# The first feed-forward tiles from un-normed activations, scaled at their eviction, with four smaller moves around them

## The edit

The matmuls of the first four feed-forward units (gate and up of tiles 0 and 1) take X times the norm's gain, without the division by the root mean square; the sum of squares is made behind the first of them, and VectorE multiplies their results by 1/rms on the way out of PSUM. The properly normed XN and its parts are made meanwhile, into other buffers (FXH, FXL), for tile 2 and on. Beside that, the fourth output unit is worked off in two pieces, with a split buffer of its own; the modulation sums get three slots and 3 instead of 4 sums for two feed-forward tiles of layer 0 (27 of the 48 there instead of 36); norms and angles that were made at the start and the end of the feed-forward move to attention steps; inside the feed-forward loop the product goes ahead of the second weight split; and the 32 rope key matmuls go, four at a time, between the units of the recurrence's input.

```diff
 RING = 6
-ADA_FF0 = 2 * (NF - 4)
+ADA_SLOTS = 3
+ADA_FF0 = ADA_SLOTS * (NF - 4) // 2
...
         SC = soft[:, 4 * T:8 * T].rearrange("p (s t) -> p s t", s=4)
...
-        SG = SC
+        SG = SC[:, 0:2, :]
+        GS = SC[:, 2:4, :]
+        US = PR[:, 2:4, :]
+        FXH, FXL = attn_split[:, 2], attn_split[:, 3]
...
+        def fills_wait(u):
+            return u in [at + len(FUSED) - KC + HELD for at in FUSED_AT]
+
         def split_of(u):
+            if fills_wait(u):
+                return wide_splits
             if u % SPLITS < 2:
...
+            for s in range(ADA_SLOTS):
+                gp.dma_start(ada_parts[s], w_ada[s]).then_inc(ada_landed[s], 16)
+            with gp.Fori(1, 48 // ADA_SLOTS) as i:
+                for s in range(ADA_SLOTS):
+                    gp.wait_ge(ada_used, i * ADA_SLOTS + (s + 1 - ADA_SLOTS))
+                    gp.dma_start(ada_parts[s],
+                                 w_ada[bass.ds(i * ADA_SLOTS + s, 1)].rearrange("o p e -> (o p) e")).then_inc(ada_landed[s], 16)
...
                     if c == HELD - 1:
                         group_values(layer, earlier)
                     out_part(bank["wo", c], out_at + c, PAIR_ORDER[EARLY:7])
+                begin(bank["wo", HELD])
+                out_part(bank["wo", HELD], out_at + HELD, PAIR_ORDER[:EARLY], first=True)
                 pe.wait_ge(heads_lo, base + 16)
-                for c in range(HELD):
-                    mm = out_part(bank["wo", c], out_at + c, PAIR_ORDER[7:8], last=True, signal=c > 0)
+                for c in range(HELD + 1):
+                    mm = out_part(bank["wo", c], out_at + c, PAIR_ORDER[7 if c < HELD else EARLY:], last=True, signal=c > 0)
                     mm.then_inc(tile_for["res"], handed(bank["wo", c], "res"))
-                for c in range(HELD, KC):
+                for c in range(HELD + 1, KC):
                     u = out_at + c
                     begin(bank["wo", c])
                     mm = out_part(bank["wo", c], u, PAIR_ORDER, first=True, last=True, signal=True)
                     mm.then_inc(tile_for["res"], handed(bank["wo", c], "res"))
-                keep_busy(3)
-                chunk_sum(7)
-                keep_busy(WARM)
 
...
-                def gate_up(f, par, u, i, waits, fresh=False):
-                    for which, (s, done, bank) in enumerate(((silu_done, gate_ready, par), (ff_ready, up_ready, 2 + par))):
-                        if waits:
-                            pe.wait_ge(s, f + (base - 1))
+
+                def early_gate_up(f, par, u):
+                    for which, done in enumerate((gate_ready, up_ready)):
+                        bank = ff_bank(layer, which, par)
+                        begin(bank)
+                        ready = (xh_ready, xl_ready) if f == 0 and which == 0 else (None, None)
+                        mm = split_T(PS[:, bank, 0:T], u + which, None, XH, XL, *ready)
+                        mm.then_inc(done, 1)
+                        if f == 0 and which == 0:
+                            chunk_sum(7)
+
+                def gate_up(f, par, u, i, fresh=False):
+                    for which, (s, done) in enumerate(((silu_done, gate_ready), (ff_ready, up_ready))):
+                        pe.wait_ge(s, f + (base - 1))
                         ready = (xh_ready, xl_ready) if fresh and which == 0 else (None, None)
-                        mm = split_T(PS[:, bank, 0:T], u + which, i, XH, XL, *ready)
+                        mm = split_T(PS[:, ff_bank(layer, which, par), 0:T], u + which, i, FXH, FXL, *ready)
                         mm.then_inc(done, 1)
...
                 u = LAYER_AT[layer] + PROJ_UNITS[layer]
-                gate_up(0, 0, u, None, False, fresh=True)
-                gate_up(1, 1, u + 2, None, False)
+                early_gate_up(0, 0, u)
+                early_gate_up(1, 1, u + 2)
+                for by in made:
+                    pe.wait_ge(took[by], made[by])
                 down(0, 0, u + 4, None, first=True)
                 u += 5
-
-                with pe.Fori(0, (NF - 2) // 2) as i:
+                for m in range(2):
+                    gate_up(m + 2, m, u + 3 * m, None, fresh=m == 0)
+                    down(m + 1, 1 - m, u + 3 * m + 2, None)
+                u += 6
+
+                with pe.Fori(0, (NF - 4) // 2) as i:
                     for m in range(2):
-                        gate_up(i * 2 + (m + 2), m, u + 3 * m, i, True)
-                        down(i * 2 + (m + 1), 1 - m, u + 3 * m + 2, i)
-                u += 6 * ((NF - 2) // 2)
+                        gate_up(i * 2 + (m + 4), m, u + 3 * m, i)
+                        down(i * 2 + (m + 3), 1 - m, u + 3 * m + 2, i)
+                u += 6 * ((NF - 4) // 2)
                 down(NF - 1, (NF - 1) % 2, u, None, last=True)
...
-            begin(bank["kr", 0])
-            pe.wait_ge(rope_hi, 1)
-            pe.wait_ge(rope_lo, 1)
-            for b in range(NB):
-                at = 2 * b * ROPE
-                for k in range(KC):
-                    pe.matmul(PS[:, bank["kr", 0], at:at + 2 * ROPE].rearrange("p (s e) -> p s e", s=2),
-                              X2H[:, k, b * P:(b + 1) * P], WKR[:, :, k, :],
-                              start=b == 0 and k == 0, stop=False, skip_group_check=True)
-                    mm = pe.matmul(PS[:, bank["kr", 0], at:at + ROPE], X2L[:, k, b * P:(b + 1) * P], WKRH[:, k, :],
-                                   start=False, stop=k == KC - 1, skip_group_check=True)
-            mm.then_inc(tile_for["act"], handed(bank["kr", 0], "act"))
             for c in range(KC):
                 proj(bank["lx", c], LX_AT + c, x2)
+                if c == 0:
+                    pe.wait_ge(rope_hi, 1)
+                    pe.wait_ge(rope_lo, 1)
+                for b in range(NB):
+                    at = 2 * b * ROPE
+                    pe.matmul(PS[:, ROPE_BANK, at:at + 2 * ROPE].rearrange("p (s e) -> p s e", s=2),
+                              X2H[:, c, b * P:(b + 1) * P], WKR[:, :, c, :],
+                              start=b == 0 and c == 0, stop=False, skip_group_check=True)
+                    mm = pe.matmul(PS[:, ROPE_BANK, at:at + ROPE], X2L[:, c, b * P:(b + 1) * P], WKRH[:, c, :],
+                                   start=False, stop=c == KC - 1, skip_group_check=True)
+                if c == KC - 1:
+                    mm.then_inc(tile_for["act"], handed(ROPE_BANK, "act"))
...
-                if u >= SPLITS:
+                if u >= SPLITS and not fills_wait(u):
...
                 group_heads(layer, earliest)
+                split_hi(out_at + HELD)
                 group_turned(layer, earlier)
...
                 early_table(ACT.Sqrt)
                 for c in range(KC):
-                    if 0 < c < KC - 1:
-                        split_hi(out_at + HELD + c)
+                    if c < KC - 2:
+                        split_hi(out_at + HELD + 1 + c)
                     act.wait_ge(x_updated, due(x_updated))
+                    act.activation(XH[:, c, :], X[:, c, :], ACT.Copy, scale=colv(f"norm_ffn{layer}", c)).then_inc(xh_ready, 1)
                     act.activation(SQ[:, c, :], X[:, c, :], ACT.Square).then_inc(residual_squared, 1)
+                split_hi(LAYER_AT[layer] + PROJ_UNITS[layer] + 2)
                 std(7, D)
-                chunks_hi(XH, XN, normed, xh_ready)
 
             def feed_forward(layer):
                 base = NF * layer
...
-                def silu(f, par, waits):
+                def early_silu(f):
+                    act.wait_ge(gate_scaled, 2 * layer + f + 1)
+                    act.activation(SG[:, f, :], GS[:, f, :], ACT.Silu).then_inc(silu_done, 1)
+
+                def silu(f, par):
                     act.wait_ge(gate_ready, f + (base + 1))
-                    if waits:
-                        act.wait_ge(ff_ready, f + (base - 1))
-                    act.activation(SG[:, par, :], PS[:, par, 0:T], ACT.Silu).then_inc(silu_done, 1)
+                    act.wait_ge(ff_ready, f + (base - 1))
+                    act.activation(SG[:, par, :], PS[:, ff_bank(layer, 0, par), 0:T], ACT.Silu).then_inc(silu_done, 1)
 
                 def product_hi(f, par, waits):
                     act.wait_ge(ff_ready, f + (base + 1))
@@ -1220,41 +1252,42 @@
                     act.activation(FH[:, par, :], FA[:, par, :], ACT.Copy).then_inc(fh_ready, 1)
 
                 u = LAYER_AT[layer] + PROJ_UNITS[layer]
+                if layer:
+                    act.activation(WKRH, wkr[:, :, :], ACT.Copy).then_inc(rope_hi, 1)
+                early_table(ACT.Silu)
+                split_hi(u + 3)
+                early_silu(0)
+                chunks_hi(FXH, XN, normed, xh_ready, range(0, 2))
+                split_hi(u + 4)
+                product_hi(0, 0, False)
                 if layer == 0:
                     act.wait_ge(setup_loaded, 16 * 4)
                     act.activation(cs, cs, ACT.Silu).then_inc(c_ready, 1)
-                else:
```

(167 more changed lines are left out.)

16 lines of the change are left out of this document (7 added, 9 removed).

## The computation

```python
def rms_norm(x, g):
    y = xf * lax.rsqrt(jnp.mean(xf * xf, axis=-1, keepdims=True) + RMS_EPS)
    return (y * g).astype(x.dtype)

def first_block(...):                        # D_FF = 2816, D_MODEL = 1024, DEPTH = 2
    for i in range(DEPTH):
        ...
        h = h + heads @ w_out[i]
        hn = rms_norm(h, norm_ffn[i])
        gu = hn @ w_gate_up[i]
        h = h + (jax.nn.silu(gu[..., :D_FF]) * gu[..., D_FF:]) @ w_down[i]
    return rms_norm(h, norm_final)

def second_block(...):
    cs = jax.nn.silu(c)
    mod = cs @ w_ada[l] + b_ada[l]           # 6144 sums of 1024 products
    h = rms_norm_2(x, norm1_g[l]) * (1 + scale1) + shift1
    proj = h @ w_in[l]
    c_q, c_kv, k_rope, lru_x, lru_gate, merge_logits = jnp.split(proj, IN_SPLITS, axis=-1)
    ...
```

## Baseline

| | us |
|---|---|
| time, median of 3 runs | 1598.15 (1597.71 to 1600.4) |
| profiled execution, its own time | 1596.5 |
| its span | 1594.6 |
| TensorE busy in the span | 1441.7 (90%) |
| VectorE busy | 1080.5 (68%) |
| ScalarE busy | 772.7 (48%) |
| GpSimd busy | 512.4 (32%) |

### Profiler output for the unedited kernel

How to read it: one execution, slowest core, us unless ns; L and a number is a source line. 1 busy time by engine, 2 the same in 40 slices (tenths; PEclk the granted TensorE clock), 3 DMA queues, 4 the chain that set the end, 5 groups by cost and what they waited for, 6 DMA issues and landing times.

```text
span 1594.6 us, 24417 instructions
## 1 busy us (share of the span) xinstructions
PE 1441.7 (90%) x8338; PEld 1069.4 (67%) x8338; DVE 1080.5 (68%) x2312; ACT 772.7 (48%) x1773; POOL 512.4 (32%) x573
## 2 busy tenths in 40 slices
PE   9999999999999999999999989988877787777777
PEld 8887999998889999988989855444322232222222
DVE  6657777776667665658797577666666667666644
ACT  6655444456654444456964334444444444444432
POOL 0000011100000000000000077777777767777772
PEclk9999999999999999989999999999999999999999
DMA  8343688874444775544338399999999999999997
GB/s 307 119 133 119 214 288 288 297 255 133 133 139 155 237 248 186 182 139 144 118 119 306 109 346 409 409 409 409 409 409 409 409 410 410 410 409 409 409 410 284
DMA packets 121318, 444.05 MB, mean 278 GB/s; under 512 B 13520, under 2 KB 13664, under 8 KB 120720
## 3 DMA queue, kind: packets, MB, share of 16 engines
q0 software_dynamic: 81632, 297.80, 48.1%
q1 hardware_dynamic: 39168, 142.97, 26.5%
q10 hardware_dynamic: 432, 2.19, 0.4%
HBM read 441.86 MB, written 1.05 MB: 278 GB/s over the span
## 4 chain that ended last, share of the span: by engine, by line
PE 46%; DMA 31%; issue 6%; DVE 6%; POOL 6%; ACT 4%; DVEq 0%; POOLq 0%; ACTq 0%
DMA late<-expert_v,idx 22%; PE PS L579 8%; PE PS L588 8%; PE PS L584 8%; DMA ada<-w_ada 5%; PE PS L1019 5%; DMA attn<-expert_u,idx 4%; POOL late L523 3%; POOL attn L513 3%; PE PS L610 2%; PE PS L994 2%; PE PS L710 2%; PE PS L814 2%; PE PS L818 2%; PE PS L819 2%
## 5 line engine op out<-in xcount | busy, mean ns | idle before, releaser
L1019 PE MATMUL PS<-late,wrg 128*128 128x512 f32 x1024 | 499.0, 616 | 123.0 <-DMA late<-expert_v,idx 107.0
L2051 DVE CUSTOM_DVE_ANT_0 attn<-attn,PS 128x1024 f32<-128x1024 f32 x256 | 312.5, 1221 | 229.2 <-DMA attn<-expert_u,idx 229.1
L1019 PEld LDWEIGHTS PS<-late,wrg 128*128 128x128 f32 x1024 | 177.8, 190 | 430.6 <-DMA late<-expert_v,idx 268.2
L513 POOL DMA_INDIRECT attn<-expert_u,idx x256 | 240.3, 939 | 163.9 <-DVE idx L2035 84.2
L523 POOL DMA_INDIRECT late<-expert_v,idx x256 | 241.6, 944 | 91.1 <-PE PS L1019 47.4
L1471 DVE TENSOR_TENSOR early_splits<-ring,early_splits 128x1024 fp32r<-128x1024 f32 x168 | 205.4, 1223 | 83.1 <-ACT early_splits L1085 79.1
L1085 ACT ACTIVATE early_splits<-ring 128x1024 fp32r<-128x1024 f32 x168 | 177.0, 1054 | 46.7 <-PE PS L579 34.8
L496 POOL DMA_DIRECT2D ada<-w_ada x46 | 24.3, 528 | 545.0 <-DVE mod L1609 545.0
L1409 ACT ACTIVATE gel<-dot 128x1 f32<-128x1 f32 x256 | 51.3, 200 | 275.6 <-DVE dot L2051 275.1
L1417 ACT ACTIVATE wrg<-con,wts 128x128 f32<-128x128 f32 x256 | 102.7, 401 | 24.0 <-ACT wts L1413 1.1
L814 PE MATMUL PS<-product_split,early_splits 128*128 128x256 f32 x344 | 97.8, 284 | 5.1 <-DVE early_splits L1471 5.1
(11 more groups left out here) (350 smaller groups left out, 2514.1 us busy)
## 6 DMA issues: line engine op xcount, KB each, us to landing
ring<-wstream SPq DMA_DIRECT2D x258, 512.0 KB, 4.1
ada<-w_ada POOLq DMA_DIRECT2D x48, 512.0 KB, 4.9
attn<-expert_u,idx POOLq DMA_INDIRECT x256, 17.5
late<-expert_v,idx POOLq DMA_INDIRECT x256, 17.6
late<-wstream SPq DMA_DIRECT2D x4, 512.0 KB, 8.3
con<-const SPq DMA_DIRECT2D x1, 1360.0 KB, 10.9
MEM<-mem_t ACTq DMA_DIRECT2D x1, 1024.0 KB, 4.8
X<-x_t ACTq DMA_DIRECT2D x1, 1024.0 KB, 6.6
```

The source lines that it names most:

```text
L513: gp.indirect_dma_start(UB[i % SLOTS_U], None, expert_u, bass.IndirectOffsetOnAxis(ap=idx[:, n % 3, k:k + 1], axis=0)).then_inc(u_landed[i ...
L1019: mm = pe.matmul(PS[:, 2 * b + g, :], DIAG[:, i % 8, :], VB[i % SLOTS_V][:, g * 512:(g + 1) * 512], start=n % 8 == 0 and k == 0, stop=n % ...
L2051: ve.tensor_tensor_reduce(row, row, H2N[n // 8], 1.0, 0.0, ALU.mult, ALU.add, dot[:, n % 2, k:k + 1]).then_inc(dot_ready, 1)
```

## Forecast, written ahead of the run

TensorE was taken to set the time where the change acts; gains of 11.2 us (early start), 5 (layer 0 stalls), 1.5 (output unit) and 1 (rope keys) made about 18 to 19, taken as 18: 1580 us, range 1573 to 1588.

## On the chip

The kernel now needs 1.5% less time.

The changed kernel takes 1573.56 us (median of 8, 1571.69 to 1575.1) where the kernel before took 1597.96 us in the same rounds (median of 8, 1596.58 to 1600.4): 24.4 us less, a ratio of 0.9846 with a 95% interval of 0.9835 to 0.9857. The profiled execution took 1573.66 us, its span is 1571.8 us. VectorE is busy for 1087.9 us of the span and ScalarE for 779.3, 7 us more than before each. TensorE is busy for 1426.1 us, 15.6 less, and its share stays at 91% (90% before): the constants that it multiplied during the norm, and the first unit that trickled behind them, were counted as busy time.

What follows compares the result with a forecast made beforehand.

Steps and rivals of the forecast that it cites:

- 16.85 us of standstill in the two layers: Gaps at the feed-forward norm, 7.9 us in layer 0 and 8.95 in layer 1, to be covered by four units.
- 5.6 us left over: Both layers at the norm: last residual add, about 1.3 us, plus 1.5 us for late VectorE, in each layer.
- The expected place of the remaining stall: First seven feed-forward units: VectorE, with reciprocal, scalings, lo parts and splits, late for one; 1.5 us allowed per layer.
- the forecast's gap: TensorE's time from last output matmul to second feed-forward unit, less one unit: 7.9 us in layer 0, 8.95 in layer 1.
- the step in the forecast that gave 5 us: Layer 0's feed-forward: VectorE's waits for modulation rows delay its splits; fewer sums and a third slot bring back 5 us.
- the 7.4 us excess of 65 units: Layer 0's other 65 feed-forward units should take 186 us but take 193.3, 7.4 too many.
- A term that the forecast put at nothing: End of layer 1, last residual adds: the prediction names no gain there.
- The divided output unit and the rope keys: Output unit: 1.5 us gained over both layers; rope keys, behind which eight matmuls took 2.06 us instead of 1.1: 1 us.
- All passed on to the gather at the end: The whole gain, about 18 to 19 us, should reach the gather at the kernel's end.
- The feared way to the slower side: Splits for tiles 1 and 2 queue behind the norm; TensorE stalls, then runs at lower clock: 1600 us; slower 0.03.

## Looking back

### Why the prediction was right, and which of its terms were off

The forecast was 1580 us (1573 to 1588) and faster; measured were 1573.56 us, 24.4 us less instead of 18, and only 0.6 us inside the range. The mechanism held, but five sizes were too small, one of them put at nothing, and all erred the same way; that the sum still fell into the range was in part luck.

**The main cause is the early start of the feed-forward.** With the norm put back in front of the first tiles, and all else as changed, the kernel took 1585.22 us, so 11.7 us of the 24.4 are this. The forecast had 16.85 us of standstill in the two layers, 5.6 us left over, 11.2 us net. The net was nearly right; by the traces it is 12.5 us. What was left over: the second unit now begins 0.75 and 0.72 us later than one unit's work (2.86 us) after the last output matmul, and the first tiles lose another 1.3 us in layer 0 and 1.5 in layer 1; 4.3 us together. Most of that loss is the first interval from one down unit to the next, 9.7 and 9.8 us instead of 8.6, because VectorE is late: 0.7 and 0.8 us of it with the lo parts for tile 2's gate, the rest at the down unit of tile 1. The expected place of the remaining stall, VectorE behind the norm chain, was the right one. That the forecast's gap was larger in layer 1 (9.0 us against 7.9) is not a matter of the layer: in each of the three traces with the norm in front of the first tiles, one layer ran part of its first unit at the lower clock and took 1.1 to 1.2 us longer, layer 1 in two of them and layer 0 with the norm put back. It is the sum of both gaps that carries over.

**The second cause is the number of slots for the modulation rows, and here the step in the forecast that gave 5 us was mis-sized and its reason half wrong.** It credited "a fourth fewer sums and a third slot". With two slots and 36 sums put back, the changed kernel took 1582.06 us, 8.5 us more; with four slots and the same 36 sums it took 1573.45 us, no more than the changed kernel. And four slots alone, in the kernel before, took it to 1589.3 us, 7.4 us less. So VectorE's load was not what stalled. With two slots a row was due about 6.1 us after its issue (one tile, 8.6 us, from sum to sum, less the sum itself and the way to the issue), and rows landed after 3.8 to 8.0 us. VectorE works in the order of its program, so the wait for a row (1.85 us in the case shown) held up the weight split behind it, and TensorE stood for that (1.22 us). Fewer sums may still have a part in it: with three slots they are why a row has 14.2 to 15.0 us, and three slots with 36 sums were not tried. The forecast took the 7.4 us excess of 65 units rightly from the timeline but allowed for only 5 of it to come back; with four slots alone layer 1 began 6.9 us earlier.

**A term that the forecast put at nothing was the end of layer 1.** The change moves angles from there to attention and a weight split behind the residual adds. In the kernel before, these stood in front of the last adds on VectorE, and TensorE waited 1.30 us for what followed; in the changed kernel it doesn't wait, and the second block begins 1.45 us sooner after the last units. The traces show it, and no run tried it alone.

**The divided output unit and the rope keys** were put at 1.5 and 1 us. Between the two kernels' traces it is 2.35 us (1.1 and 1.25) up to the last output matmuls and 1.65 us at the keys. With both undone the kernel took 2.1 us more, by medians with overlapping ranges; its trace shows 1.2 us for the output units and 3.0 us for the keys. So about half of the 2.35 us is not the divided unit but something else that the change did in attention, which stays open. The gain at the keys differs between executions. Three traces have the keys in one block. In the one of the changed kernel with both undone, the unit behind them ran at the lower of TensorE's two clock levels, 1.2 GHz: 5.3 us against 2.9, eight matmuls in 1.71 us, 214 ns each, where they take 120 ns otherwise, and the granted clock of the unit is 0.50. In the kernel before it took 4.5 us, at 0.62. In the kernel before with four slots it took 2.95 us at 1.00, and there the keys and their eight units took 27.84 us, as good as the 27.72 us of the changed kernel. With the keys four at a time, the unit behind them kept a granted clock of 1.00 in the changed kernel, and ran as fast in the three other traces with this order. So the order of the keys gains 0.1 to about 3 us, by execution; what makes the clock fall is not shown. In the Trainium skill, "TensorE: Matmul & The Clock Gate", section "Wait — 56ns, not 53.3ns?" says that matmuls follow each other by N divided by 1.2 GHz at the lower clock, which would be 213 ns for 256 columns; this case's trace agrees with 214 ns.

By the traces these add up: 12.5 us for the early start, 7.0 for the stalls of layer 0, 2.35 up to the last output matmuls, 1.45 at the end of layer 1 and 1.65 at the keys make 24.95 us, where 25.0 us were gained by the start of the latent projections behind the keys. The three undoings that were timed add up to 11.7 + 8.5 + 2.1 = 22.3 us of the 24.4 between the medians.

**"All passed on to the gather at the end" was nearly so.** Of the 25.0 us, 23.4 were left at the first expert indices and 22.8 at the end of the span. Most of the 1.6 us went in one unit of the second block, behind a wait of 2.5 us that both kernels have, which ran at the lower clock in the changed kernel: its 16 first matmuls took 3.2 us there and 2.0 us in the kernel before. TensorE's code at that place is the same. Yet all five traces with the changed order (the changed kernel and four variants of it) have this unit slow, with 4.1 to 4.5 us from the end of the wait to its last eight matmuls, and both traces with the old order have it at 3.0 us. So it may be a cost of the change rather than of one execution; why, isn't shown. That the spans differ by 22.8 us and the medians by 24.4 has another reason: the profiled execution of the kernel before took 1596.5 us, 1.5 less than its median, and that of the changed kernel took its median.

The feared way to the slower side, several microseconds of stall for tiles 1 and 2, came to 1.1 and 1.2 us.

### What to carry to other kernels

A factor that is the same for all contracted elements can be applied at the eviction, so the matmuls need not wait for it; count how many units of work lie ready to cover the chain (here 11.4 us over gaps of 7.9 and 9.0), and look at what the covering engines must finish before the first unit that needs the real value. A buffer's reload time has to be held against the time from its issue until it is due (here 6.1 us with two slots and 15.0 with four), and not the engine's busy share against its capacity: with 36 sums, two slots cost 7.4 us in one kernel and 8.5 in the other, and four cost nothing, at equal work. When a change bundles several moves, run the cheap one alone on the kernel before: nearly a third of this gain (7.4 of 24.4 us) needed nothing but two more slots.

### What the runs showed of the hardware that was not expected

The constants that are multiplied during the norm don't always keep TensorE's clock up to the unit behind them. With the same `keep_busy` calls, the first normed unit of layer 0 ran its second group of eight matmuls in 0.94 us in the kernel before (granted clock 1.00), but in 1.71 us, at 0.50, in the kernel with the norm put back; in layer 1 it was the kernel before that ran it at 0.50. What TensorE did ahead of it was alike each time: constants, a wait of 0.73 us, and eight matmuls that trickled over about 3 us as the normed chunks came. So what decides it is not shown.

Loads of 512 KB for the modulation rows landed after 3.8 to 8.0 us in the same stretch, with a median of 4.9, while all transfers together moved 279 GB/s; against the 6.1 us until a row is due it is the slow ones that decide whether two slots are enough.
